# A bidirectional gated recurrence by chunks: one score matrix for both directions, and block products of decays formed by the general-purpose engine

**Profile.** One profiled execution on the slowest core, in us unless ns is written; L12 is line 12 of the kernel. 1 busy time (PEld: TensorE's weight loads), 2 busy tenths in 40 slices (PEclk: granted clock), 3 DMA queues, 4 the chain that ended last, 5 costly groups with the idle time before them and its releaser, 6 DMA issues.

```text
span 4234.5 us, 44964 instructions
## 1 busy us (share of the span) xinstructions
PE 3337.8 (79%) x19039; PEld 2620.7 (62%) x19039; DVE 1842.1 (44%) x2524; ACT 1080.7 (26%) x1415; POOL 42.0 (1%) x44
## 2 busy tenths in 40 slices
PE   8795676649878878999969567664778774999996
PEld 3694433336556678997769543333757673788885
DVE  0226642353243343220042664235444334888886
ACT  1312122210010023110031211221000023777774
POOL 0000000000000000000000000000000000000001
PEclk9896686669787688999989678667768686999997
DMA  7220000002101013221111000000000003999996
GB/s 304 72 78 10 1 2 0 0 1 80 70 29 61 2 67 130 75 73 60 60 40 70 21 1 2 0 0 1 1 1 1 1 2 146 363 396 398 395 397 223
DMA packets 63075, 384.99 MB, mean 91 GB/s; under 512 B 6640, under 2 KB 12720, under 8 KB 21808
## 3 DMA queue, kind: packets, MB, share of 16 engines
q1 hardware_dynamic: 53296, 343.95, 21.2%
q0 software_dynamic: 5328, 19.40, 1.2%
q10 hardware_dynamic: 4272, 19.06, 1.1%
HBM read 356.01 MB, written 26.38 MB: 90 GB/s over the span
## 4 chain that ended last, share of the span: by engine, by line
PE 76%; DVE 15%; ACT 4%; DVEq 2%; issue 2%; DMA 1%; POOL 0%; ACTq 0%; SPq 0%; POOLq 0%
PE ps L434 12%; PE ps L998 9%; PE ps L438 6%; PE ps L924 5%; PE ps L1002 4%; PE ps L457 4%; PE ps L685 3%; PE ps L668 3%; PE ps L781 3%; PE ps L794 2%; PE ps L793 2%; PE ps L588 2%; PE ps L697 2%; DVE st L1696 1%; DVE work L1625 1%
## 5 line engine op out<-in xcount | busy, mean ns | idle before, releaser
L434 PE MATMUL ps<-work_r,work_r 128*128 128x320 f32 x3328 | 521.5, 315 | 84.7 <-DVE work_r L1475 84.7
L1066 ACT ACTIVATE work<-ps 128x512 f32<-128x512 f32 (+9 forms) x489 | 199.1, 439 | 1413.1 <-PE ps L811 330.6
L434 PEld LDWEIGHTS ps<-work_r,work_r 128*128 128x128 f32 x3328 | 502.8, 192 | 86.6 <-ACT work_r L1066 44.3
L998 PE MATMUL ps<-hi_r,sw_r 128*128 128x512 f32 x1632 | 397.8, 397 | 17.1 <-ACT hi_r L1066 10.2
L998 PEld LDWEIGHTS ps<-hi_r,sw_r 128*128 128x128 f32 x1632 | 309.5, 191 | 81.8 <-issue 17.9
L438 PE MATMUL ps<-work_r,work_r 128*128 128x320 f32 x1664 | 260.9, 309 | 0.0
L2003 DVE TENSOR_TENSOR raw_r<-ring,hi_r 128x2048 fp32r<-128x2048 f32 x104 | 233.6, 2289 | 37.1 <-ACT hi_r L1066 37.1
L438 PEld LDWEIGHTS ps<-work_r,work_r 128*128 128x128 f32 x1664 | 248.3, 188 | 0.0
L2003 DVE TENSOR_TENSOR raw_r<-work,hi_r 128x2048 fp32r<-128x2048 f32 x100 | 224.7, 2289 | 36.0 <-ACT hi_r L1066 35.9
L588 PE MATMUL ps<-work 64*128 64x128 f32 x1280 | 154.5, 408 | 80.6 <-DVE work L1625 59.2
L1066 ACT ACTIVATE hi_r<-ring 128x2048 fp32r<-128x2048 f32 x104 | 193.4, 1909 | 67.2 <-PE ps L1002 57.9
(11 more groups left out here) (329 smaller groups left out, 4799.1 us busy)
## 6 DMA issues: line engine op xcount, KB each, us to landing
ring<-stream_d SPq DMA_DIRECT2D x217, 1024.0 KB, 5.7
work<-stream_d SPq DMA_DIRECT2D x100, 1024.0 KB, 8.6
moe_x<-work POOLq DMA_DIRECT2D x17, 512.0 KB, 4.8
work<-moe_x SPq DMA_DIRECT2D x17, 512.0 KB, 10.3
moe_y<-work ACTq DMA_DIRECT2D x17, 512.0 KB, 8.1
sw<-sw_d ACTq DMA_DIRECT2D x2, 2336.0 KB, 18.2
x<-x_in ACTq DMA_DIRECT2D x1, 2560.0 KB, 22.2
y<-x SPq DMA_DIRECT2D x5, 512.0 KB, 3.5
```

What stands on the lines that cost most here:

```text
L434: mm(out, stat(hi, k), mov(x_, k, i), start=(k == 0 and x_ == 0), stop=False)
L998: mm(ps[:, bank, :], a[:, k * P:(k + 1) * P], moving(w_, k), start=(k == 0 and a is hi), stop=False)
L1066: return act(dst, src, ACT.Copy)
```

**Timings so far.**

- median of 3 runs: 4240.15 us (4223.59 to 4242.42)
- the profiled execution's own time: 4236.12 us
- its span in the profile: 4234.5 us
- PE, DVE, ACT, POOL busy over the span: 3337.8, 1842.1, 1080.7, 42.0 us
- mean granted PE clock: 0.826 of full

**Computes.**

```
f = lb[d] + (1 - lb[d]) * sigmoid(fx[d])        # decay of each token and key
k = 1 - f
S_t = diag(f_t) S_{t-1} + k_t v_t^T             # state, 64 x 64 for a head
o_t = S_t^T q_t
```

**Patch.** Both directions are treated together. The decays are no longer taken as logarithms: `decay[d]` starts as `f` itself, and at each level, now from m = 1 up to 64, holds the product of `f` over each block of m tokens, at the block's first token. A query half is multiplied by the decay product of its partner block, a key half likewise, in place (`longer`, on POOL), so that queries and keys reach one level further each time; then two neighbouring block products are multiplied into one. The forward scores of a level lie in one half of the queries' columns, the backward ones in the other half, so both go into one score matrix: for each head PE makes two products of 64 query columns (forward and backward keys) in place of one of 128 in each direction. DVE copies 8 steps of 5 chunks instead of 16, under masks that are the sum of the two directions' (7 additions). The logarithms, running sums, exponentials and DVE's products of the levels are gone. PSUM holds three chunks in turn. POOL works in two groups of chunks (0 to 2, and 3 to 4), each after PE has finished that group's scores of the step before; each call of `longer` is 6 products and 2 drains. After the last level the keys are already scaled to the chunk's end; transposes, copies, state updates and the carried states of both directions follow, and one pass of outputs with three products per head.

```diff
-FACTORS = ((46, 48), (2, 4))
+HG_GROUPS = ((0, 3), (3, NT))
...
         @block.gpsimd
         def _(pool):
+            def longer(l, m, group):
+                qf, qb, kf, kb = (slot(a, 2) for a in (HG_QF, HG_QB, HG_KF, HG_KB))
+                decay = [slot(a, 2) for a in HG_T]
+                a, b = (x_ * P for x_ in HG_GROUPS[group])
+                n = (b - a) // (2 * m)
+                view = lambda ap: ap.rearrange("p (s t) -> p s t", s=2)[:, :, a:b].rearrange(
+                    "p s (n h m) -> p s n h m", h=2, m=m)
+                whole = lambda d, half: view(decay[d])[:, :, :, half, 0:1]
+                wide = lambda d, half: whole(d, half).to_broadcast([P, 2, n, m])
+                for d, q_, k_ in ((0, qf, kf), (1, qb, kb)):
+                    near = 1 - d
+                    nc.gpsimd.tensor_tensor(view(q_)[:, :, :, near], view(q_)[:, :, :, near], wide(d, 1 - near), ALU.mult)
+                    last = nc.gpsimd.tensor_tensor(view(k_)[:, :, :, 1 - near], view(k_)[:, :, :, 1 - near], wide(d, near), ALU.mult)
+                last.then_inc(S("hg_qk"), 1)
+                pool.drain()
+                for d in range(2):
+                    last = nc.gpsimd.tensor_tensor(whole(d, 0), whole(d, 0), whole(d, 1), ALU.mult)
+                last.then_inc(S("hg_decay"), 1)
+                pool.drain()
+
             for l in range(DEPTH):
-
+                pool.wait_ge(S("hg_q1"), at("hg_q1", l, 1))
+                for step in range(1, 8):
+                    for group in range(2):
+                        pool.wait_ge(S("hg_s"), at("hg_s", l, NT * step + HG_GROUPS[group][1]))
+                        longer(l, 1 << (step - 1), group)
                 pool.wait_ge(S("ml_kp"), at("ml_kp", l, 1))
...
+                for step in range(8):
+                    m = 1 << (step - 1) if step else 0
                     for c in range(NT):
+                        n = NT * step + c
+                        if step == 0 and c == 0:
+                            pe.wait_ge(S("hg_k0"), at("hg_k0", l, 1))
+                        elif step == 1 and c == 0:
+                            pe.wait_ge(S("hg_q1"), at("hg_q1", l, 1))
+                        elif step > 1 and c in (0, HG_GROUPS[1][0]):
+                            pe.wait_ge(S("hg_qk"), at("hg_qk", l, 2 * (step - 2) + (1 if c == 0 else 2)))
+                        if n >= 3:
+                            pe.wait_ge(S("hg_sf"), at("hg_sf", l, n - 2))
...
+                                for k_, q_, half in ((HG_KF, HG_QF, 1), (HG_KB, HG_QB, 0)):
+                                    last = mm(near(out, half), slot(k_ + p)[r_, cols], near(slot(q_ + p)[r_, cols], half),
+                                              start=True, stop=True)
+                        last.then_inc(S("hg_s"), 1)
+                pe.wait_ge(S("hg_qk"), at("hg_qk", l, 14))
+                pe.wait_ge(S("hg_sf"), at("hg_sf", l, 8 * NT))
+                for d in range(2):
+                    transposes((HG_KF, HG_KB)[d], 3 * d, S("hg_tr"))
...
+                        mm(out, V_[:, c, 64 * h:64 * h + 64], att[:, c, e, p, :], start=True, stop=False)
+                        for d in range(2):
+                            last = mm(out, state[d][64 * e:64 * e + 64, c, p, :],
+                                      slot((HG_QF, HG_QB)[d] + p)[64 * e:64 * e + 64, c * P:(c + 1) * P],
+                                      start=False, stop=(d == 1))
+                    last.then_inc(S("hg_o"), 1)
...
                 for d in range(2):
+                    act(slot((HG_KF, HG_KB)[d], 2), slot(PJ_F[d], 2), ACT.Sigmoid, scale=-1.0).then_inc(S("hg_sig"), 1)
+                for d in range(2):
+                    act(slot(HG_T[d], 2), slot(PJ_F[d], 2), ACT.Sigmoid).then_inc(S("hg_sig"), 1)
...
-                            if c == 1 and step < 7:
-                                factors(step)
-                                ve.drain()
-                                if step < 6:
-                                    factors_log(step + 1)
...
+                for i in range(7):
+                    tt(mask[i], level(0, 1 << i), level(1, 1 << i), ALU.add)
...
+                tt(slot(HG_K0, 2), kf, kb, ALU.add).then_inc(S("hg_k0"), 1)
...
+                tt(qf, q2, decay[0], ALU.mult)
+                tt(qb, q2, decay[1], ALU.mult).then_inc(S("hg_q1"), 1)
+
+                for step in range(8):
+                    for c in range(NT):
+                        n = NT * step + c
+                        ve.wait_ge(S("hg_s"), at("hg_s", l, n + 1))
+                        src = ps[:, 2 * (n % 3):2 * (n % 3) + 2, 0:256].rearrange("p e (s t) -> p e s t", s=2)
+                        if step == 0:
+                            last = tt(att[:, c], src, ident[:, None, None, :].to_broadcast([P, 2, 2, P]), ALU.mult)
+                        else:
+                            last = v.copy_predicated(att[:, c], mask[step - 1].bitcast(U32)[:, None, None, :].to_broadcast([P, 2, 2, P]), src)
+                        last.then_inc(S("hg_sf"), 1)
```

More of the change, by code:

```diff
@@ L562, in hgrn @@
                 V_ = slot(PJ_HV, 2).rearrange("p (c v) -> p c v", c=NT)
[L563 to L569, removed]
-                    for c in range(NT):
+                att = slot(HG_ATT, 4).rearrange("p (c e s t) -> p c e s t", c=NT, e=2, s=2)
@@ new lines, in hgrn @@
+                state = [slot(HG_S + d).rearrange("p (c s v) -> p c s v", c=NT, s=2) for d in range(2)]
+                for step in range(8):
+                    m = 1 << (step - 1) if step else 0
+                    for c in range(NT):
+                        n = NT * step + c
[7 more added lines that the diff above has]
+                            pe.wait_ge(S("hg_sf"), at("hg_sf", l, n - 2))
@@ L577, in hgrn @@
                     last.then_inc(S("hg_u"), 1)
[L578 to L600, removed]
-                            mm(out, V_[:, c, 64 * h:64 * h + 64], att[:, c, e, p, :], start=True, stop=False)
-                            last = mm(out, sin[64 * e:64 * e + 64, c, p, :],
-                                      slot(8 + p)[64 * e:64 * e + 64, c * P:(c + 1) * P], start=False, stop=True)
-                        last.then_inc(S("hg_o"), 1)
@@ L1568, in hgrn @@
[L1568 to L1576 removed]
+                        a = (kf, kb)[d][:, p * T:(p + 1) * T]
@@ L1577, in hgrn @@
+                ve.wait_ge(S("hg_decay"), at("hg_decay", l, 14))
+                for d in range(2):
+                    ve.wait_ge(S("hg_u"), at("hg_u", l, d + 1))
+                    place_of = lambda c: ((6, 7, 0)[(NT * d + c) // 4], (NT * d + c) % 4 * P)
+                    bank, col = place_of(0)
+                    cp(fin[:, d * P:(d + 1) * P], ps[:, bank, col:col + P])
                     for c in ((1, 2, 3) if d == 0 else (4, 3, 2)):
                         nxt = c + 1 if d == 0 else c - 1
-                        bank, col = (7, c * P) if c < 4 else (6, 256)
+                        bank, col = place_of(c)
+                        for p in range(2):
+                            last = stt(state[d][:, nxt, p], state[d][:, c, p], decay[d][:, p * T + c * P:p * T + c * P + 1],
+                                       ps[:, bank, col + 64 * p:col + 64 * p + 64], ALU.mult, ALU.add)
@@ L1642, in hgrn @@
-                    ve.drain()
+                for c in range(NT):
+                    ve.wait_ge(S("hg_o"), at("hg_o", l, c + 1))
+                    for e in range(2):
+                        r_ = slice(64 * e, 64 * e + 64)
+                        last = cp(o[r_, :, c * P:(c + 1) * P], ps[r_, 1 + 2 * (c % 2) + e, 0:256].rearrange("p (s t) -> p s t", s=2))
+                    last.then_inc(S("hg_of"), 1)
+                ve.drain()
                 o2 = slot(H0, 2)
```

167 lines of the change are left out of this document (53 added, 114 removed).

**After the run.** Change in run time: -3.6%.

| | before | after |
|---|---|---|
| median of 4 runs each, us | 4232.14 (4223.59 to 4242.42) | 4079.27 (4078.10 to 4087.68) |
| ratio, 95% interval | | 0.9642 (0.9611 to 0.9673) |
| profiled execution, its span | 4236.12, 4234.5 | 4078.1, 4076.5 |
| the stage, layer 0 and layer 1 | 206.21, 198.90 | 126.56, 126.20 |

What follows compares the result with a forecast made beforehand. The stage was held bound by a chain round PE, DVE and ACT, no engine full. Terms of 19.5, 65, 12 and 31 us made 127.5 us a layer, 150 us less in all: 4090 us, range 4035 to 4175 us.

Steps and rivals of the forecast that it cites:

- the round through DVE's differences and ACT: Old kernel's levels: a chain round PE, DVE and ACT, 14 times a layer, starts a level every 7.84 us.
- head, to POOL's first product: Start of the new stage: scaled keys, decays, queries and PE's first step, done at 19.5 us.
- seven levels: New level loop: six periods of 9.5 us and the last level's own POOL work, 65 us a layer.
- turn and state: After the last level: exposed transposes, copies, state updates and DVE's chain, 12 us a layer.
- outputs: End of the stage: one pass of 20 heads, 120 records and DVE's last copy, 31 us a layer.
- the ring: Level loop: three PE chunks, four POOL products and handovers, 7.7 us at the higher clock, 9.9 us at the lower.
- One of the signs named: New trace's levels: PE would wait for POOL some 4 us in each.
- A: Rival, levels: POOL costs about 1.28 us an instruction, 20.4 us a level, 4243 us or more; chance 0.09.
- B: Rival, levels: POOL's elements cost 3.4 ns, 13.6 us a level, 58 us more, 4148 us; chance 0.15.
- C: Rival, levels: PE's weight loads and products take turns, 63 us more, 4153 us, at most 4195; chance 0.11.
- D: Rival, levels: DVE's masked copies and POOL's products exclude each other, 51 us more, 4141 us; chance 0.08.
- E: Rival, levels and outputs: POOL cheap, PE at the higher clock, 5.7 us a level, 75 us less, 4015 us; chance 0.09.

Runs made afterwards that it cites:

- experiment 12: Kernel before the change, with the levels' differences of log decays and their exponentials left out: 4186.73 us, ratio 0.9876.
- experiment 5: Changed kernel with the seven levels done first forwards, then backwards, into the same score matrix: 4085.22 us, ratio 0.9623.
- experiment 6: Changed kernel with all five chunks in one group, so POOL and PE don't overlap: 4150.22 us, one run.
- experiment 3: Changed kernel with 32 moving query columns instead of 64 in each product of a level, half the scores left out: 4083.91 us, one run.
- experiment 9: Changed kernel with the levels' products split, DVE forming the forward direction's and POOL the backward one's: 4065.32 us, ratio 0.9575.
- experiment 1: Changed kernel with the levels' products done by DVE between its copies instead of by POOL: 4068.58 us, ratio 0.9598.
- experiment 4: Changed kernel with the forward score product over all 128 query columns, the backward one overwriting its half: 4080.57 us, ratio 0.9619.
- 10: Changed kernel with products split between DVE and POOL, forward product over 128 query columns, and outputs in pairs of heads: 4002.43 us, ratio 0.9421.

**Why the prediction was right.**

*The place.* Most of what was given back was PE's idle time in the stage: 61 of 79.6 us in layer 0 by the windows, the rest being 18 us less of PE's busy time in fewer and differently timed records. Experiment 12 shows that the round through DVE's differences and ACT was on the path, and experiment 5 that the joint pass is worth only 2.6 us a layer. Of the 152 us in the stages 40 are thus shown for the levels' differences and exponentials. The products from chunk to chunk in two groups, without a stop in PE at a level's end, are shown by experiment 6 (34 us a layer lost without them). The scores of both directions in layer 0 take 118.6 us in the kernel before, 94.0 without differences and exponentials (experiment 12), 79.3 with block products in turn (experiment 5) and 77.2 in the changed kernel. So 25 us came with the exponentials' chain, 15 from the rest of the new scheme (the products made by groups beside PE's scores and not between two levels, three chunks in PSUM in place of two, one first step), and 2 from the joint pass. These are differences of windows whose clocks differ (0.66 and 0.70 in the two runs of the kernel before, 0.78 and 0.67 in experiment 12, 0.50 in the last two), and within the 15 no run separates the third chunk in PSUM. The parts of the second head and turn (20.9 us), of the shorter first head (10 us) and of the single output pass (7 us) are read from the windows and have no run of their own.

*The terms,* for layer 0:

| term | forecast | measured |
|---|---|---|
| head, to POOL's first product | 19.5 | 19.6 |
| seven levels | 65 | 64.0 |
| turn and state | 12 | 10.1 |
| outputs | 31 | 32.8 |
| sum | 127.5 | 126.6 |

The sum was right to 1 us, partly because errors cancel. The levels were priced alike at 9.5 us; they run from 11.2 to 8.84. POOL's fixed price was 0.15 us and not 0.30 (with 0.16 us of pause behind each of the four drains of a level), its price by the element 1.7 ns as taken (1.72) but 2.5 ns in the first levels. The clock was 0.50 in all levels and not a mix of 0.65. So PE's floor of 8.6 us and POOL's early levels, not the ring at a mean clock, set the pace. The ring at the lower clock had been put at 9.9 us. In the last levels it can be read off: POOL's four products 3.2 us, PE's start 0.1 us behind them (400.60), three chunks 48 x 0.107 = 5.1 us, and 0.4 us until POOL starts (406.12). That is 8.84 us, a quarter of a microsecond above PE's floor. Outputs: each head took 1.66 us, where the forecast had 1.68 for the lower clock, and that clock held for nearly all of them; at the higher one, which the second direction had before, they would have been near 19 us, so that 31 came out is in part luck. State updates had been put at 4.8 us for 80 records, the price at a clock of 0.50, and took 2.9 us of PE at 0.87, the main part of the 1.9 us of the turn. One of the signs named did not come: PE was to wait for POOL some 4 us in each level, and waited 2.5 us at most and 0.2 us in the later ones, since at 0.50 it was itself nearly as slow as the level.

*Outside the stages* the span is 5.6 us shorter: 1.1 us before the first, 12.2 us less between them (1814.7 to 1802.5 us) and 7.6 us more behind (1684.8 to 1692.4 us). No part of the work there was changed. What moved it was not traced to a line. Of the 11 us between the 4090 us forecast and the 4079.27 us measured these are about half; the stages gave 2 us more than the 150 forecast, and the rest is the 4 us by which the median was to lie above the profiled execution and lay 1.2.

*The rivals.* A (POOL dear by the instruction) is false at 0.15 us. B (elements dear) is true in kind for runs of one and two elements and small in size: the first two periods are 1.7 and 0.7 us above the forecast's 9.5. C (weight loads not covered) is false: five chunks take 8.6 us, and experiment 3 shows that only the loads count. D is false for this kernel's copies and true for products with two inputs in SBUF (experiment 9), which the change doesn't have beside POOL in its levels. E failed on the clock, not on POOL alone: at 0.50 PE's floor is 8.6 us however cheap the products are, as experiment 1 shows. The Trainium skill's 2.2 ns an element of POOL ("GPSIMD Engine Reference", section "Performance versus the Vector engine") lies between the two prices measured here, 1.7 and 2.5 ns; by the forecast's own estimate it would have made the sum some 7 us higher, about 134 us against the 126.6 measured; its rule that such work belongs on the vector engine agrees with experiment 1 (0.55 us on DVE, 0.80 to 1.12 us on POOL, and a stage 7 us shorter).

**What to carry to other kernels.**

Price a level of such a loop as a ring, once at each of PE's clocks, and ask which engine's own total it can't go below; here that floor, 80 weight loads at the lower clock, made the choice between DVE and POOL worth only 7 us a layer and the overlap of chunks 34 us. When a second pass is removed, count its head and turn too, which were 20.9 of 80 us here, and what the new scheme takes out of the first head, another 10 us. Then look for the next stage by records and clock: the outputs, which the change hardly touched, held 21 to 22 us a layer for a change of order alone.

**What was not expected of the hardware.**

- PE stayed at a granted clock of 0.50 through 60.04 us of unbroken records of 64 moving columns (experiment 1), and had 0.99 to 1.00 in some of the levels in which half the records had 128 columns (experiments 4, 10), though 0.50 in others (experiment 4): where it rose, more work took less time. The same holds for outputs by order: 0.53 one head after the other, 1.00 in pairs (0.86 in layer 1). Why the clock rises there is not settled by these runs.
- Records for the two halves of the array's columns, one behind the other, take the time of one: two heads in 0.95 us at the higher clock and 1.67 us at the lower, where one head alone takes 0.94 and 1.66 us.
- Products on DVE and POOL with both inputs in SBUF lengthen each other: 0.55 to 1.52 us and 1.17 to 1.49 us.
- On POOL a product's elements cost 2.5 ns in runs of one and two, 1.7 ns in long ones, and the instruction some 0.15 us.
